# The second half's read-out tables of a state-space mixer, on GpSimd or on VectorE

**Profile.** One profiled execution on the slowest core, in us unless ns is written; L12 is line 12 of the kernel. 1 busy time (PEld: TensorE's weight loads), 2 busy tenths in 40 slices (PEclk: granted clock), 3 DMA queues, 4 the chain that ended last, 5 costly groups with the idle time before them and its releaser, 6 DMA issues.

```text
span 1330.1 us, 18585 instructions
## 1 busy us (share of the span) xinstructions
PE 1218.0 (92%) x6479; PEld 1057.5 (80%) x6479; DVE 851.3 (64%) x1337; ACT 331.4 (25%) x610; POOL 469.1 (35%) x386
## 2 busy tenths in 40 slices
PE   3778989694799899999999999999999999999994
PEld 0178988463597688898898899899899899899893
DVE  2988596999788367745645655655654654654648
ACT  2373424222333367220120121121121121121023
POOL 1100001140000052427436536536536536535636
PEclk9979999797889899999999999999999999999998
DMA  8915244596531123101201101201201101110004
GB/s 187 305 33 105 53 93 132 160 224 167 136 99 66 48 80 111 64 33 32 63 32 32 63 32 32 63 32 32 63 32 32 63 32 32 63 33 30 32 0 142
DMA packets 80009, 101.63 MB, mean 76 GB/s; under 512 B 25506, under 2 KB 62534, under 8 KB 79716
## 3 DMA queue, kind: packets, MB, share of 16 engines
q1 hardware_dynamic: 57744, 80.59, 20.7%
q0 software_dynamic: 4944, 17.08, 4.3%
q10 hardware_dynamic: 17284, 3.47, 1.3%
HBM read 89.53 MB, written 9.49 MB: 74 GB/s over the span
## 4 chain that ended last, share of the span: by engine, by line
PE 79%; DVE 6%; DMA 4%; issue 3%; ACT 3%; POOL 2%; ACTq 1%; SPq 1%; POOLq 0%; DVEq 0%
PE bank L1298 23%; PE bank L1300 23%; PE bank L1299 23%; DMA raw<-in_w_ada 2%; POOL acc L498 2%; PE bank L1311 1%; PE bank L1486 1%; PE bank L1485 1%; ACTq L512 1%; PE bank L1420 1%; PE bank L1402 1%; PE bank L1344 1%; PE bank L1484 1%; DVE x_lo L936 1%; ACT x_hi L542 1%
## 5 line engine op out<-in xcount | busy, mean ns | idle before, releaser
L498 POOL TENSOR_TENSOR acc<-acc,gated 128x512 f32<-128x512 f32 x288 | 401.5, 1394 | 400.5 <-DVE gated L1262 361.5
L1298 PE MATMUL bank<-x_hi,w_hi 128*128 128x384 f32 x960 | 324.5, 338 | 4.1 <-issue 2.7
L1300 PE MATMUL bank<-x_hi,w_lo 128*128 128x384 f32 x960 | 322.3, 336 | 0.0
L1299 PE MATMUL bank<-x_lo,w_hi 128*128 128x384 f32 x960 | 322.0, 335 | 0.0
L1262 DVE TENSOR_TENSOR gated<-bank,gate_b 128x512 f32<-128x512 f32 x288 | 194.2, 687 | 118.5 <-PE bank L1300 104.6
L1298 PE MATMUL bank<-w_hi,f_hi 128*128 128x512 f32 x576 | 224.4, 390 | 1.8 <-DVE w_lo L1243 1.2
L1300 PE MATMUL bank<-w_hi,f_lo 128*128 128x512 f32 x576 | 224.4, 390 | 0.0
L1299 PE MATMUL bank<-w_lo,f_hi 128*128 128x512 f32 x576 | 224.3, 389 | 0.0
L822 ACT ACTIVATE relu<-bank 128x384 f32<-128x384 f32 x96 | 47.2, 493 | 649.4 <-PE bank L1300 646.4
L1252 DVE TENSOR_TENSOR f_tmp<-relu 128x384 f32<-128x384 f32 x96 | 65.2, 680 | 212.4 <-ACT relu L822 212.4
L1298 PEld LDWEIGHTS bank<-x_hi,w_hi 128*128 128x128 f32 x960 | 181.1, 189 | 8.7 <-issue 7.0
(11 more groups left out here) (298 smaller groups left out, 1417.6 us busy)
## 6 DMA issues: line engine op xcount, KB each, us to landing
raw<-in_w_mlp SPq DMA_DIRECT2D x64, 512.0 KB
raw<-in_w_ada SPq DMA_DIRECT2D x48, 512.0 KB
x_tile<-in_x_sample POOLq DMA_DIRECT2D x8, 512.0 KB, 8.8
raw<-in_w_in SPq DMA_DIRECT2D x8, 512.0 KB
raw<-in_w_out SPq DMA_DIRECT2D x8, 512.0 KB
x_again<-in_x_sample POOLq DMA_DIRECT2D x8, 512.0 KB, 3.8
out<-acc SPq DMA_DIRECT2D x8, 512.0 KB, 2.6
u_rows<-proj ACTq DMA_DIRECT2D x4, 576.0 KB, 4.9
```

The costliest lines, as they stand in the source:

```text
L498: GP.tensor_tensor(a, a, BT[i % 4][:], ALU.add).then_inc(s.acc, 1)
L1298: mm(out, sh_, mh, start=first, stop=False)
L1299: mm(out, sh_, ml, start=False, stop=False)
L1300: return mm(out, sl, mh, start=False, stop=last)
```

**Starting point.**

| what | before |
|---|---|
| time, median of 3 runs | 1334.11 us (1331.54 to 1334.27) |
| the profiled execution, its own time | 1332.0 us |
| its span in the profile | 1330.1 us |
| PE, TensorE matmuls busy | 1218.0 us (92%) |
| DVE, VectorE busy | 851.3 us (64%) |
| POOL, GpSimd busy | 469.1 us (35%) |
| granted TensorE clock, mean | 0.966 of full speed |
| first table operation on VectorE (L912) | starts at 233.27 us |
| kernels from the tables begin on TensorE (L1466) | 247.90 us |
| GpSimd's `turn_local` DMA issues | 257.99 to 289.06 us |

**Computes.**

```python
def _ssm_mixer(u, p, h0):                 # u: (batch, n, 512), 32 groups of 16 channels
    ug = u.astype(F32).reshape(bsz, n, SSM_G, SSM_P)
    y = p["ssm_d"].astype(F32) * ug
    for d in range(2):                    # forward, backward
        a_bar, b_bar = _discretize(...)
        bu = jnp.einsum("gnp,blgp->blgn", b_bar, uc)
        if h0 is not None:
            bu = bu.at[:, -1 if rev else 0].add(a_bar * h0[d])
        _, h = lax.associative_scan(_combine, (jnp.broadcast_to(a_bar, bu.shape), bu),
                                    reverse=rev, axis=1)
        cmat = lax.complex(p["ssm_c_re"][d], p["ssm_c_im"][d])
        y = y + jnp.real(jnp.einsum("gpn,blgn->blgp", cmat, h))
    ...
    y = jax.nn.gelu(y)
    return y * jax.nn.sigmoid(jnp.dot(y, p["ssm_w_glu"])), finals

def _layer(x, cvec, p, rows, h0):
    sh1, sc1, g1, sh2, sc2, g2 = _adaln(cvec, p["w_ada"], p["b_ada"])
    h = _rmsnorm(x, p["norm_mix"]) * (1 + sc1) + sh1
    proj = jnp.dot(h, p["w_in"])
    pool_out = _pool_mixer(proj[..., :512], ...)
    ssm_out, finals = _ssm_mixer(proj[..., 512:], p, h0)
    x = x + g1 * jnp.dot(jnp.concatenate([pool_out, ssm_out], axis=-1), p["w_out"])
    h = _rmsnorm(x, p["norm_mlp"]) * (1 + sc2) + sh2
    f = jnp.square(jax.nn.relu(jnp.dot(h, p["w_mlp1"])))
    return x + g2 * jnp.dot(f, p["w_mlp2"]), finals
```

**Patch.**

`from_state` is called on VectorE for half a alone. The four calls of half b are written out on GpSimd, which runs them before `turn_local`, once `C1` and `C2` are complete. They use a temporary buffer of their own. TensorE's `kernel_pair` for half b waits for GpSimd's semaphore.

```diff
--- before.py
+++ after.py
@@ -140,6 +140,7 @@
     C2 = at("c_turned", [P, Q, SP], R_X + 58 * KBYTE)
     CS = at("c_rows", [P, 8, 3, N], R_X + 62 * KBYTE)
     TPQ = at("fold_pq", [P, 1152], R_S)
+    FSP = at("fold_pool", [P, 1024], R_A + 8 * KBYTE)
     TP, TQ = at("fold_p", [P, 576], R_S), at("fold_q", [P, 576], R_S + 2304)
     AR_, AI_ = ([at(f"a{8 << i}_{n}", [P, Q], R_S + 4608 + 512 * (i - 1) + 256 * k) for i in range(1, 7)]
                 for k, n in enumerate(("re", "im_signed")))
@@ -194,7 +195,7 @@
              "st_in", "str_ready", "h0_ready", "in_mm", "in_ev", "in_part", "ud_w0", "ud_w1", "ud_w2", "ud_w3", "u_in0", "u_in1",
              "wbt", "wbt_first", "wbt_mm", "wb_ready", "st_mm", "st_part", "st_act", "st_dve", "cs_in", "c_mm", "c_ready", "dd_in", "dd_ready",
              "pad_zero", "rz_zero", "pad_act", "pad_read", "inv_in", "inv_read", "pooled", "pw_in", "map_mm", "map_ev",
-             "ca_ready", "kk_mm", "kk_ready", "loc_in0", "loc_in1", "filled", "cx_h", "y_mm", "y_ev", "yd_w0", "yd_w1", "yr0", "yr1", "yr2",
+             "ca_ready", "ca_pool", "fs_a", "fs_b", "kk_mm", "kk_ready", "loc_in0", "loc_in1", "filled", "cx_h", "y_mm", "y_ev", "yd_w0", "yd_w1", "yr0", "yr1", "yr2",
              "row2", "cols2", "gates_w", "acts", "part_ev", "gated", "xt_in0", "xt_in1", "xc_in", "root_inv", "gb_in", "y_split_hi", "y_split", "so", "so_hi",
              "mix_hi", "mix_pool", "mix_ready", "acc", "f_ready", "fin_mm", "fin_ready", "fin_out", "no_in",
              "y_final", "out_w", "tabs", "ada0", "sqr"]
@@ -449,6 +450,23 @@
                 gp.wait_ge(s.inv_in, 16 * gi)
             gp.dma_start(INV[:], inv_count[gi].partition_broadcast(P)).then_inc(s.inv_in, 16)
 
+        gp.wait_ge(s.c_ready, 16)
+        gp.wait_ge(s.in_mm, 24)
+        for n in range(4):
+            d, h = n // 2, n % 2
+            q0 = d * G + GB + 8 * h
+            out = CA[1][:, d, 8 * h:8 * h + 8, :].rearrange("n g (j p) -> n g j p", p=SP)
+            powers = [t_[:, 1:L + 1, q0:q0 + 8] if d == 0 else t_[:, L:0:-1, q0:q0 + 8] for t_ in (PR, PI)]
+            pr, pi = (t_.rearrange("n e q -> n q e").unsqueeze(3).to_broadcast([P, 8, L, SP]) for t_ in powers)
+            c1, c2 = (t_[:, q0:q0 + 8, :].unsqueeze(2).to_broadcast([P, 8, L, SP]) for t_ in (C1, C2))
+            tmp = FSP[:].rearrange("n (g j p) -> n g j p", g=8, p=SP)
+            if n:
+                gp.wait_ge(s.ca_pool, n)
+            GP.tensor_tensor(tmp, c2, pi, ALU.mult).then_inc(s.fs_a, 1)
+            GP.tensor_tensor(out, c1, pr, ALU.mult).then_inc(s.fs_b, 1)
+            gp.wait_ge(s.fs_a, n + 1)
+            gp.wait_ge(s.fs_b, n + 1)
+            GP.tensor_tensor(out, out, tmp, ALU.add).then_inc(s.ca_pool, 1)
         for b in range(2):
             for h in range(2):
                 turn_local(b, h)
@@ -1172,10 +1190,9 @@
 
         scan(0, beside_first)
         dve.wait_ge(s.c_ready, 16)
-        for b in range(2):
-            for d in range(2):
-                for h in range(2):
-                    from_state(b, d, h)
+        for d in range(2):
+            for h in range(2):
+                from_state(0, d, h)
         dve.wait_ge(s.st_act, 32)
         scan(1, lambda k: None)
         for w in range(N_GLU):
@@ -1453,7 +1470,7 @@
 
         def kernel_pair(b, i):
             if i == 0:
-                pe.wait_ge(s.ca_ready, 4 * (b + 1))
+                pe.wait_ge(s.ca_pool if b else s.ca_ready, 4)
                 if b == 0:
                     pe.wait_ge(s.dd_ready, 1)
                     pe.wait_ge(s.c_ready, 16)
```

**Forecast.** VectorE was taken to set the pace: 12 x 2.4 = 29 us lost against 14.6 won, net +14, with TensorE's delay overlapping, so 1334.1 + 14 = 1348 us, range 1338 to 1361.

**After the run.** New time over old: 1.0054, so slower.

| what | before | after |
|---|---|---|
| time, median | 1333.43 us (6 runs, 1331.36 to 1334.29) | 1340.45 us (6 runs, 1337.35 to 1342.71) |
| ratio | | 1.0054, 95% interval 1.0040 to 1.0068 |
| the profiled execution, its own time and span | 1332.0, 1330.1 us | 1340.75, 1338.4 us |
| first table operation on VectorE starts | 233.27 us | 234.21 us |
| TensorE begins kernels from the tables | 247.90 us | 271.12 us |

The change made the kernel slower by 7.0 us. The last two rows place it: the stage between the first table operation and the second half's read-outs became 7.7 us longer, and what follows is as long as before. The second scan sets the end of that stage: from its start to those read-outs it is 65.97 us before and 66.00 after.

What follows compares the result with a forecast made beforehand.

Steps and rivals of the forecast that it cites:

- VectorE sets the pace around the change: Around the table groups and second scan: VectorE runs without a gap, so time won or lost there reaches the end nearly whole.
- The relief alone: Second half's tables taken off VectorE before the second scan: 262.50 - 247.88 = 14.6 us won.
- the rival: At the tables: engines hardly disturb each other, GpSimd done by 266, scan 14.6 us earlier, about 1320 us; faster, chance 0.11.
- GpSimd's operations hold VectorE up one by one: From about 233 us: VectorE has no idle time until the scan ends, so each of 12 GpSimd operations delays it.
- Each of them costs VectorE 2.4 us, 29 us in all: At the tables: 12 GpSimd operations cost VectorE some 2.4 us each, 29 us against 14.6 won, net +14 us.
- The time of an operation of 128x1024: GpSimd's table operations: estimated 2.5 us each, 30 us in all, from 1.28 us for 128x512 undisturbed.
- TensorE's delay and the scan's overlap instead of adding: Before the second read-outs: TensorE's work ends near 341, the delayed scan delivers at 342.5, so the end moves about 14 us.
- The rest of the kernel keeps its length: After the second scan: time won or lost on VectorE ahead of it goes to the end nearly whole.

**Why the prediction had the direction right and the size wrong.**

The main cause of the measured loss is that the two engines take turns. While GpSimd runs an operation that reads SBUF (the cores' on-chip memory), a VectorE operation with both inputs in SBUF stands still, and the other way round. In the changed kernel the twelve table operations that VectorE kept took 36.9 us in place of 14.6, a loss of 22.3 us, against 14.6 us of work taken off it. That is 7.7 us more before the second half's read-outs (the products with which TensorE reads the outputs out of the scanned states); the time rose by 7.0 us, from 1333.43 to 1340.45. With GpSimd's twelve operations turned into writes that read nothing (the second half's tables left out), VectorE kept its 1.22 us per operation and the kernel took 1315.8 us, so the waiting is tied to GpSimd's reading. It takes two SBUF inputs on VectorE's side: in the kernel before, a VectorE operation with one input in PSUM (`bank`, TensorE's output) ran wholly beside a GpSimd sum (494.90 to 496.18 us) and kept its usual 0.69 us, while the next one, with both inputs in SBUF, took 1.10.

```profile
494.91 0.69 DVE L1150 TENSOR_TENSOR acc<-acc,bank 128x512 f32<-128x512 f32 x1 [0.16 <-PE bank L1300]
```

The Trainium skill says so in SBUF — State Buffer, section Who interferes with whom: a VectorE instruction with two SBUF inputs contends with a GpSimd instruction that reads SBUF, not with one that only writes. The trace agrees on both halves: 2.92 to 3.25 us beside reads, 1.22 us beside writes.

- **VectorE sets the pace around the change: right.** The relief alone, 14.6 us, shortened the stage up to the second half's read-outs by 14.6 us (95.20 to 80.60), with nothing lost on the way. In every run in which GpSimd left the second scan alone, those read-outs began 65.97 to 66.02 us after the scan did. (GpSimd "done by 266", in the rival, should have been 263, that is 233 + 30; nothing hung on it.)
- **GpSimd's operations hold VectorE up one by one: right.** The starts interleave one for one, and with only six of the twelve moved the kernel took 1336.5 us, 3.7 above its kernel before: about half of the loss.
- **Each of them costs VectorE 2.4 us, 29 us in all: wrong, and this is the step that failed.** It measured 1.86 us each, 22.3 in all. The mechanism was right and this term of the sum was too large. Two errors of size make the 6.5 us between 12 x 2.4 = 28.8 and 22.3.
  - The time of an operation of 128x1024 was estimated as 2.5 us by doubling a contiguous 128x512 sum of 1.28 us. With VectorE held back, the products take 2.01 us and the sums 2.34, a mean of 2.12. That is 0.38 x 12 = 4.6 us too much. The products are cheaper because one operand is the powers of the decay, which repeat each value 16 times in the innermost dimension: with that operand a sum takes 2.01 us as well, and a product of two contiguous tiles takes 2.34.
  - The stop is shorter than the operation that causes it. A scan operation of 0.68 us took 2.38 beside a product of 2.01 and 2.72 beside a sum of 2.34, so the stops were 1.70 and 2.04, some 0.3 us less than GpSimd's own time. The prediction took off 0.1. In the changed kernel the difference is 2.12 - 1.86 = 0.26 us, which makes (0.26 - 0.1) x 12 = 1.9 us. The trace shows where it comes from: at each change of turns the engine that goes on needs less than its own full time. In the changed kernel VectorE's second operation ended 1.08 us after GpSimd's (240.24 after 239.16), not 1.22, and GpSimd's next sum ended 2.19 us after that, not 2.34. So each change gives back some 0.14 us, and there are two for each GpSimd operation. The rows that the prediction read showed it already: there GpSimd's sum ended 1.15 us after VectorE's subtraction in place of 1.28, and VectorE's product 0.55 us after GpSimd's sum in place of 0.69.
- **TensorE's delay and the scan's overlap instead of adding: right.** The delayed chain was: tables of the first half, TensorE's kernels made from them, its read-outs of the first half. TensorE's first kernels came 23 us late, at 271.1 us (the prediction had 277), and its work up to the second half's read-outs ended at 334.0 (341 predicted), 3.1 us ahead of the scan's first result. With GpSimd's work put behind the first half's tables, TensorE had the first kernels on time and the program still took 1339.0 us: in both places that were tried the twelve operations cost about the same, as VectorE is busy in both.
- **The rest of the kernel keeps its length: right.** From the second half's read-outs to the end it is 1001.6 us before and 1001.3 after.

With the stops as measured where GpSimd's work ran beside the second scan, the sum is 8 x 1.70 + 4 x 2.04 - 14.6 = 7.2 us, near the 7.7 us of the stage and the 7.0 of the time, where the forecast had 14. On GpSimd's price alone there is a figure in the Trainium skill: GPSIMD Engine Reference, section 3.1, gives 4497 ns for a two-input sum over 2048 elements. Half of it, an estimate of 2.25 us for 1024, lies near the 2.34 us that the sums measured here, and above the 2.01 us of the products.

**What to carry to other kernels.**

Where VectorE sets the pace and both engines read SBUF as here, work moved from VectorE to GpSimd pays only if VectorE's stop per moved operation is shorter than the operation it gives up: here 1.86 us against 1.22, a loss of about 0.6 us for each, at both shares and in both places that were tried. Look in the trace for the sign that it happens: operations of VectorE that take longer only while GpSimd runs, such as 1.10 in place of 0.69 us. Then price GpSimd's operation in the very form that is moved, by a run in which it is alone, since doubling another form's duration gave 2.5 us for what takes 2.01 and 2.34.

**What the runs showed of the hardware.**

- GpSimd and VectorE alternated strictly, one operation each, over all twelve GpSimd operations, although VectorE's operations stood in an unbroken row: neither engine was starved, with VectorE operations of 1.22 us or of 0.68.
- A change of turns took 0.13 to 0.15 us less than waiting for one engine and then running the whole operation on the other.
- A VectorE operation of 128x512 with one input in PSUM kept its 0.69 us beside a GpSimd sum that reads SBUF.
- With VectorE idle, on GpSimd a 128x1024 operation whose second operand was the powers, each value repeated 16 times innermost, took 2.01 us, others 2.34, for sums and products alike.
- GpSimd's writes of 128x1024 took 0.95 us beside VectorE's two-input operations of 1.22 us, and neither became longer; with VectorE idle such a write took 0.96.
